# Second normalised tiles of an encoder block brought into the transposed mix by DMA transposes instead of TensorE transposes and ScalarE copies

### Which function is being tuned?

```python
def rmsnorm(x, g, eps=EPS):
    xf = x.astype(jnp.float32)
    y = xf * lax.rsqrt(jnp.mean(xf * xf, axis=-1, keepdims=True) + eps) * g.astype(jnp.float32)
    return y.astype(x.dtype)

def centred_dwconv(h, w_conv, b_conv):      # h: (B, S, C), width 3, zero padding
    hp = jnp.pad(h, ((0, 0), (1, 1), (0, 0)))
    return (w_conv[0] * hp[:, :-2] + w_conv[1] * hp[:, 1:-1] + w_conv[2] * hp[:, 2:] + b_conv)

# D_MODEL 1024, SEQ 4096, D_FF 2816
    mixed = jnp.concatenate([o_da.reshape(B, S, DA_WIDTH), o_ft], axis=-1)
    x = x + mixed @ w_out[l]
    h = rmsnorm(x, g_ffn[l])
    up = centred_dwconv(h @ w_up[l], w_conv[l], b_conv[l])
    gate, val = up[..., :D_FF], up[..., D_FF:]
    x = x + (jax.nn.silu(gate) * val) @ w_down[l]
    return rmsnorm(x, g_final)
```

### What was edited?

The eight TensorE transposes and the ScalarE copy of each tile are taken out, and their PSUM pairs leave the rotation. SyncE issues one DMA transpose per tile instead, from `xn2` straight into `mixT`, with one semaphore for every four tiles in turn. The square of tile k, which writes `xn2`, now waits until the DMA transpose of tile k-2 has landed, and the first chunk of a block waits for the DMA transposes of its tiles. In SyncE's order the first five stand behind the loads of the down weights `Wdn` and ahead of that of `gfin`; later ones stand behind the stores of y. The rows of `mixT` become 4112 elements long, with the tiles' columns starting at element 16, so the up projection addresses a flat view of it.

```diff
--- before.py
+++ after.py
@@ -61,8 +61,10 @@
         def sem(name):
             return st.enter_context(nc.semaphore(name))
 
-        mixT = sb("mixT", [128, 8, S_LEN + 4], BF16)
-        mix = mixT[:, :, 2:S_LEN + 2]
+        MP = S_LEN + 16
+        mixF = sb("mixT", [128, 8 * MP + 16], BF16)
+        mixT = mixF[:, 0:8 * MP].rearrange("p (k n) -> p k n", n=MP)
+        mix = mixT[:, :, 16:MP]
         Wout = sb("Wout", [128, KC, D], BF16)
         xA = sb("xA", [128, 4, D], F32)
         ident = sb("ident", [128, 128], BF16)
@@ -825,7 +827,8 @@
             s_y = [sem("f_y%d" % i) for i in range(NX1)]
             s_wup = [sem("f_wup%d" % i) for i in range(NW)]
             s_outp, s_x1, s_sq, s_var, s_rstd, s_xn = (sem("f_" + n) for n in ("outp", "x1", "sq", "var", "rstd", "xn"))
-            s_tr, s_h2T, s_edge = sem("f_tr"), sem("f_h2T"), sem("f_edge")
+            s_edge = sem("f_edge")
+            s_h2T = [sem("f_h2T%d" % i) for i in range(4)]
             s_up, s_ctr, s_cnv, s_silu, s_aT = sem("f_up"), sem("f_ctr"), sem("f_cnv"), sem("f_silu"), sem("f_aT")
             s_down, s_res, s_sqE, s_varE, s_rstdE, s_yn = (sem("f_" + n) for n in ("down", "res", "sqE", "varE", "rstdE", "yn"))
 
@@ -837,10 +840,6 @@
             jobs = []
             for k in range(5):
                 jobs.append(("out", k))
-                if k >= 2:
-                    jobs.append(("turn", k - 2))
-            jobs.append(("turn", 3))
-            jobs.append(("turn", 4))
             for b in range(NB):
                 for i in range(NCH):
                     for gv in range(2):
@@ -849,11 +848,7 @@
                     k = 4 * b + 5 + j
                     if k < NT:
                         jobs.append(("out", k))
-                        if j >= 1:
-                            jobs.append(("turn", k - 1))
                     jobs.append(("down", 4 * b + j))
-                    if (j == 3 or k == NT - 1) and k < NT:
-                        jobs.append(("turn", k))
             place = {job: n for n, job in enumerate(jobs)}
 
             def pair(kind, i):
@@ -863,8 +858,6 @@
             def freed(kind, i):
                 if kind == "out":
                     return s_x1, i + 1
-                if kind == "turn":
-                    return s_h2T, i + 1
                 if kind == "up":
                     return s_cnv, 2 * i + 2
                 return s_res, i + 1
@@ -874,7 +867,14 @@
                 if n >= 4:
                     e.wait_ge(*freed(*jobs[n - 4]))
 
+            def wait_turned(e, k):
+                e.wait_ge(s_h2T[k % 4], 16 * (k // 4 + 1))
+
             def f_sync(e):
+                def turn(k):
+                    e.wait_ge(s_xn, k + 1)
+                    e.dma_start_transpose(out=mix[:, :, k * 128:(k + 1) * 128], in_=xn2[k % 2][:]).then_inc(s_h2T[k % 4], 16)
+
                 def load_wup(n):
                     if n >= NW:
                         e.wait_ge(s_up, 2 * (n - NW + 1))
@@ -898,6 +898,8 @@
                 e.wait_ge(s_wdnc, 16 * 11)
                 for i in range(0, NCH, 11):
                     e.dma_start(out=Wdn[:, i:i + 11, :], in_=wdn_s[i * 128:(i + 11) * 128, :].rearrange("(i p) n -> p i n", p=128)).then_inc(s_wd, 16)
+                for k in range(5):
+                    turn(k)
                 e.dma_start(out=gfin[:], in_=gfin_d.partition_broadcast(128)).then_inc(s_gfin, 16)
                 for b in range(NB):
                     for i in range(NCH):
@@ -906,10 +908,13 @@
                             load_wup(n + 3)
                         if i in (2, 6) and b < NB - 1:
                             load_x(4 * b + 5 + (0 if i == 2 else 1))
-                    for j in range(4):
-                        store_y(4 * b + j)
-                        if j < 2 and 4 * b + 7 + j < NT:
-                            load_x(4 * b + 7 + j)
+                    for j in range(5):
+                        if j >= 1:
+                            store_y(4 * b + j - 1)
+                            if j < 3 and 4 * b + 6 + j < NT:
+                                load_x(4 * b + 6 + j)
+                        if j < 4 and 4 * b + 5 + j < NT:
+                            turn(4 * b + 5 + j)
                 for slot in range(NX1):
                     e.wait_ge(s_y[slot], 16 * len(range(slot, NT, NX1)))
 
@@ -953,14 +958,6 @@
                             ins = e.matmul(pp[:, half * 512:(half + 1) * 512], lhsT=mix[:, kc, k * 128:(k + 1) * 128], rhs=Wout[:, kc, half * 512:(half + 1) * 512], start=(kc == 0), stop=(kc == KC - 1))
                     ins.then_inc(s_outp, 1)
 
-                def turn(k):
-                    pt_k = pair("turn", k)[:, 0:512].bitcast(BF16)
-                    wait_pair(e, "turn", k)
-                    e.wait_ge(s_xn, k + 1)
-                    for kc in range(KC):
-                        ins = e.transpose(pt_k[:, kc * 128:(kc + 1) * 128], xn2[k % 2][:, kc * 128:(kc + 1) * 128], ident[:])
-                    ins.then_inc(s_tr, 1)
-
                 def down_half(b, j, half):
                     g = 4 * b + j
                     pp = pair("down", g)
@@ -978,48 +975,36 @@
                 e.wait_ge(s_wo, 16)
                 for k in range(5):
                     out_proj(k)
-                    if k >= 2:
-                        turn(k - 2)
-                turn(3)
-                turn(4)
                 e.wait_ge(s_edge, 2)
                 for b in range(NB):
                     for i in range(NCH):
                         n = b * NCH + i
                         e.wait_ge(s_wup[n % NW], 16 * (n // NW + 1))
                         if i == 0:
-                            e.wait_ge(s_h2T, min(4 * b + 5, NT))
+                            for k in range(4 * b + 1 if b else 0, min(4 * b + 5, NT)):
+                                wait_turned(e, k)
                         for gv in range(2):
                             pp = pair("up", 2 * n + gv)
                             wait_pair(e, "up", 2 * n + gv)
                             for half in range(2):
-                                col = 1 + b * 512 + half * 257
+                                col = 15 + b * 512 + half * 257
                                 for kc in range(KC):
-                                    ins = e.matmul(pp[:, 255 + half * 257:512 + half * 257], lhsT=wup[n % NW][:, gv, kc, :], rhs=mixT[:, kc, col:col + 257], start=(kc == 0), stop=(kc == KC - 1))
+                                    ins = e.matmul(pp[:, 255 + half * 257:512 + half * 257], lhsT=wup[n % NW][:, gv, kc, :], rhs=mixF[:, kc * MP + col:kc * MP + col + 257], start=(kc == 0), stop=(kc == KC - 1))
                             ins.then_inc(s_up, 1)
                     for j in range(4):
                         k = 4 * b + 5 + j
                         if k < NT:
                             out_proj(k)
-                            if j >= 1:
-                                turn(k - 1)
                         down_half(b, j, 0)
-                        if j == 3 and k < NT:
-                            turn(k)
                         down_half(b, j, 1)
-                        if j < 3 and k == NT - 1:
-                            turn(k)
 
             def f_scalar(e):
                 def square(k):
                     e.wait_ge(s_x1, k + 1)
                     if k >= 2:
-                        e.wait_ge(s_tr, k - 1)
+                        wait_turned(e, k - 2)
                     c = k % 8
                     e.activation(out=xn2[k % 2][:], in_=x1(k), func=AF.Square, accum_out=ssF[:, c:c + 1]).then_inc(s_sq, 1)
-
-                def transposed(k):
-                    e.activation(out=mix[:, :, k * 128:(k + 1) * 128], in_=pair("turn", k)[:, 0:512].bitcast(BF16).rearrange("p (k m) -> p k m", k=KC), func=AF.Copy)._wait_ge(s_tr, k + 1).then_inc(s_h2T, 1)
 
                 def final_square(g):
                     j = g % 4
@@ -1035,9 +1020,6 @@
 
                 for k in range(5):
                     square(k)
-                    if k >= 1:
-                        transposed(k - 1)
-                transposed(4)
                 e.wait_ge(s_wcv, 32)
                 for b in range(NB):
                     for i in range(NCH):
@@ -1050,11 +1032,7 @@
                         if j >= 1:
                             final_square(4 * b + j - 1)
                         if k < NT:
-                            if j >= 1:
-                                transposed(k - 1)
                             square(k)
-                            if j == 3 or k == NT - 1:
-                                transposed(k)
                     final_square(4 * b + 3)
 
             def f_vector(e):
@@ -1091,8 +1069,8 @@
                     e.scalar_tensor_tensor(out=tgv[n % 2][:, gv, :], in0=pp[:, 255:767], scalar=wcv[:, 0, ch:ch + 1], in1=tgv[n % 2][:, gv, :], op0=ALU.mult, op1=ALU.add)._wait_ge(s_ctr, 2 * n + gv + 1).then_inc(s_cnv, 1)
```

(4 more changed lines are left out.)

### What does the profiler show before the change?

How to read it: one execution, slowest core, us unless ns; L and a number is a source line. 1 busy time by engine, 2 the same in 40 slices (tenths; PEclk the granted TensorE clock), 3 DMA queues, 4 the chain that set the end, 5 groups by cost and what they waited for, 6 DMA issues and landing times. The chain is left out here.

```text
span 2388.1 us, 50981 instructions; the slowest of 8 cores (2370.8 to 2388.1 us)
## 1 busy us (share of the span) xinstructions
PE 2300.4 (96%) x20752; PEld 1602.7 (67%) x20752; DVE 1300.5 (54%) x1949; ACT 1572.7 (66%) x1945; POOL 334.4 (14%) x334
## 2 busy tenths in 40 slices
PE   5899989999999999999998999999999999999998
PEld 2444467777777777777775775858586776858584
DVE  4775324444433344466542675848475665748484
ACT  4554389999999999999996543525353444535252
POOL 2000000000000000000000221303132221313131
PEclk9999999999999999999999999999999999999999
DMA  8233253332233211332320733415242433324141
GB/s 177 85 107 89 64 41 48 48 43 40 44 48 48 43 37 40 70 63 63 68 59 21 240 102 115 151 55 184 71 161 87 147 102 132 124 97 153 52 168 45
DMA packets 143751, 210.94 MB, mean 88 GB/s; under 512 B 77296, under 2 KB 102512, under 8 KB 142064
## 3 DMA queue, kind: packets, MB, share of 16 engines
q1 hardware_dynamic: 92464, 184.08, 24.9%
q0 software_dynamic: 51056, 23.60, 8.6%
HBM read 199.78 MB, written 48.76 MB: 104 GB/s over the span
## 5 line engine op out<-in xcount | busy, mean ns | idle before, releaser
L702 ACT ACTIVATE Eb<-p 128x1024 bf16<-128x1024 f32 x1024 | 969.9, 1034 | 34.2 <-PE p L616 17.5
L640 PEld LDWEIGHTS p<-VA,Eb 128*128 128x128 bf16 x8192 | 546.6, 98 | 236.5 <-issue 17.8
L640 PE MATMUL p<-VA,Eb 128*128 128x129 bf16 x8192 | 641.7, 221 | 12.1 <-issue 7.7
L998 PE MATMUL p<-mixT,wup 128*128 128x257 bf16 x5632 | 628.0, 274 | 11.8 <-DMA wup<-wup_s 9.3
L998 PEld LDWEIGHTS p<-mixT,wup 128*128 128x128 bf16 x5632 | 546.3, 97 | 93.8 <-issue 14.1
L1034 ACT ACTIVATE tgv<-p,wcv 128x512 f32<-128x512 f32 x352 | 273.4, 777 | 254.3 <-PE p L998 254.3
L1091 DVE SCALAR_TENSOR_TENSOR tgv<-p,wcv,tgv 128x512 f32<-128x512 f32 x352 | 264.1, 750 | 94.3 <-ACT tgv L1034 94.3
L972 PE MATMUL p<-Wdn,aT 128*128 128x512 bf16 x1408 | 309.6, 379 | 0.0
L943 POOL TENSOR_TENSOR aT<-tgv 128x512 bf16<-128x512 f32 x176 | 223.7, 1271 | 424.6 <-DVE tgv L1092 424.6
L1092 DVE SCALAR_TENSOR_TENSOR tgv<-p,wcv,tgv 128x512 f32<-128x512 f32 x352 | 264.3, 751 | 12.5
L972 PEld LDWEIGHTS p<-Wdn,aT 128*128 128x128 bf16 x1408 | 136.6, 98 | 159.6
(11 more groups left out here) (173 smaller groups left out, 1955.9 us busy)
## 6 DMA issues: line engine op xcount, KB each, us to landing
wup<-wup_s SPq DMA_DIRECT2D x176, 512.0 KB, 3.4
xt<-x SPq DMA_DIRECT2D x32, 512.0 KB, 3.9
wup_s<-w_up POOLq DMA_DIRECT2D x16, 704.0 KB, 11.4
xA<-x SPq DMA_DIRECT2D x20, 512.0 KB, 4.4
y<-xA SPq DMA_DIRECT2D x20, 512.0 KB, 2.6
QB<-q_s SPq DMA_DIRECT2D x128, 64.0 KB, 2.3
y_s<-Yb SPq DMA_DIRECT2D x64, 128.0 KB, 1.8
xA<-y_s SPq DMA_DIRECT2D x16, 512.0 KB, 7.7
```

Source lines behind the costliest of these rows:

```text
L640: ins = e.matmul(bank(n, g)[:, k * 129:(k + 1) * 129], lhsT=Eb[:, si % NE, c, j * 128:(j + 1) * 128], rhs=VA[:, kt, h, :], start=(kt == 0 ...
L702: ins = e.activation(out=Eb[:, si % NE, :, :].rearrange("p c n -> p (c n)"), in_=ps[:, 0:1024], func=AF.Exp, scale=0.125)
L998: ins = e.matmul(pp[:, 255 + half * 257:512 + half * 257], lhsT=wup[n % NW][:, gv, kc, :], rhs=mixT[:, kc, col:col + 257], start=(kc == 0) ...
```

### How long did it take before?

| what | value |
|---|---|
| median of 3 runs | 2563.12 us |
| runs | 2387.83, 2738.53, 2563.12 us |
| span of the profiled execution, slowest core (core 3) | 2388.1 us (its own time among the runs: 2387.83 us) |
| spans of the eight cores in it | 2370.8 to 2388.1 us, granted clock 0.990 to 0.992 |
| TensorE matmul busy | 2300.4 us, 96% of the span |
| VectorE, ScalarE, GpSimd busy | 1300.5 us (54%), 1572.7 us (66%), 334.4 us (14%) |
| DMA | 210.94 MB, 88 GB/s mean |

### Faster or slower?

About level: a run takes 0.22% more time than it did.

The changed kernel took 2395.8 us at the median of 22 runs, the kernel before 2389.17 us at the median of 22 runs beside them. In some runs of either kernel the cores of one die were granted a lower clock and took longer, which the medians include and the ratio leaves out. The ratio is 1.0022, with a 95% interval of 1.0014 to 1.003: about 5 us slower (0.0022 x 2389), within 2%. Rows of the change are from core 0 of its trace, on such a die, and not from its slowest core; rows of the kernel before are from its slowest core, core 3.

The account below looks back on a forecast made before the run. The prediction took TensorE as the limit in the last stage. From 2388 us it took 16.5 us for transposes removed, added 24 us at the stage's start and 11 us in seven blocks: 2407 us, range 2374 to 2468 us.

Parts of the forecast that it names:

- the price of one DMA transpose: Issue to landing of one 256 KB DMA transpose: estimated at 5 to 8 us, 6.5 us used, with no row pricing it.
- Transposes off TensorE: Last stage, TensorE: one tile's eight transposes take 0.61 us on the path; 27 tiles behind the start gain 16.5 us.
- ScalarE's copies give nothing: Last stage, ScalarE: copies of 1025 ns, 27.7 us for 27 tiles, stand beside the path; removing them gains nothing.
- The start: Stage's start: transposes queue behind down weights, tiles 2 and 4 wait for buffers; first up projection about 1358 us, losing 24 us.
- Blocks: Seven later blocks: last tile's DMA transpose, 6.5 us against about 4.9 us available, loses 1.6 us each, 11 us in all.
- The warning of over 2% slower: Slow DMA transposes of 12 us: blocks lose 50 us, the start's chain another 16 us, about 2470 us; slower: 0.27.
- The fast case: DMA transposes land in 3 us and slip between the weight packets: about 2380 us.

### Why was the prediction right in direction and wrong in its sizes?

The forecast was a little slower, within 2%, at 2407 us (2374 to 2468 us), by a sum of 16.5 us gained on TensorE, 24 us lost at the stage's start and 11 us lost in the blocks: 18 us slower. The measured ratio of 1.0022 is about 5 us slower. Direction and range held, but the size was off by more than three times. All three terms were mis-sized, and one was not there at all. The step that failed is the price of one DMA transpose, taken as 6.5 us from issue to landing: it was 3.1 us at the median. That alone took away the whole loss in the blocks and a third of the chain at the start.

**The main cause of the outcome.** The change takes 12.5 us off the stretch from the first to the last up matmul (1003.7 to 991.2 us) and gives 14.3 us back ahead of it (27.7 to 42.0 us between the first output projection and the first up matmul), because the first five DMA transposes wait for 5.6 MB of down weights that SyncE has issued just before them. With those loads cut up and moved behind the first block's chunks, the first DMA transpose landed in 3.3 us instead of up to 17.7 us, the start shrank to 29.1 us, and the kernel was 9.3 +- 1.0 us faster than before. With the first five tiles transposed by TensorE as before and the other 27 by DMA, it was 10.8 +- 1.6 us faster.

**Transposes off TensorE, 16.5 us.** Right mechanism, wrong size: the sum used the busy time of the group, 0.61 us for a tile's eight matmuls. In a run of matmuls the end of one group lies under the next, and the step from the first transpose to the next matmul was 0.45 us. 27 tiles at 0.45 us are 12.2 us, and 12.5 us was measured.

**ScalarE's copies give nothing.** Right: they stood beside the path, and the gain is accounted for by TensorE's step alone.

**The start, 24 us.** The mechanism was right in each link: the first transpose held by the down weights, then tile 2, then tile 4, each with a square, root, norm and landing. The first landing came 29.7 us after the first output projection, near the forecast of 32 us (1338 - 1305.9). The failed size is the landing of one transpose: taken as 6.5 us in the chain, it was 3.1 us, so the chain took 13.6 us (1346.8 - 1333.2) and not 20 us. The loss was 14.3 us on the mean of four cores. With a buffer for each of the five tiles, and the loads left ahead, the start took 34.0 us: 8.0 us of the loss is the chain behind the hold, and 6.3 us stay.

**Blocks, 1.6 us in each of seven.** This step failed as a whole. It set an assumed landing of 6.5 us against a reserve of 4.9 us between a block's last norm and its up projection. The reserve was read rightly (4.5 us from issue to the up projection), but the landing is 3.1 us, so TensorE never waits for a transpose in a block: the profile names such a wait once in the whole run, at the start. Nothing in the trace of the kernel before was a DMA transpose, and plain transfers of twice the size that landed in 2.6 to 4.4 us were raised to 5 to 8 us for "2-byte scattering" with no row to support that; taken as they were, they would have given no loss here. The Trainium skill, "DMA: Bandwidth & Descriptors", section "Latency and other measured facts", puts the effective rate of a DMA transpose at 261 GB/s, and section "Anatomy of one DMA — SWDGE (gpsimd) path" a fixed cost of about 2.0 us on a DMA that GpSimd issues; an estimate from these two for 262,144 bytes is 3.0 us. These transposes are issued by SyncE, and their 3.1 us agrees all the same.

**With these sizes the sum** is -12.2 + 14.3 + 0 = +2.1 us, and the two stretches as measured give +1.8 us (14.3 - 12.5), or +3.2 us in a second trace of the change; about 5 us was measured (3.3 to 7.2 us by the interval). What is left, 2 to 3 us, may be the new layout of the transposed mix: alone in the kernel before it came out 1.5 +- 1.6 us slower on one chip and 2.7 +- 1.4 us slower on another, with no stretch of the last stage longer for it. Against that, the three altered kernels, which all have the new layout, left 1.1, -0.4 and 2.1 us between their spans and their two stretches (loads moved, five buffers, five tiles by TensorE). That is not settled.

**The clock follows the wait.** The mean granted clock of undisturbed dies was 0.987 with the change and 0.991 before. In four cores of each trace it was 0.77 to 0.81 against 0.87 to 0.89 from 1280 to 1360 us, and 1.00 from 1360 to 2320 us in both. On core 0 of the change it stood at 0.50 (the 1.2 GHz level) from 1330 to 1350 us, after TensorE had stopped at 1322.8 us to wait for the transposes until 1346.8 us. The lower mean therefore comes from the wait, and behind it the two kernels ran at the same clock.

**The warning of over 2% slower** asked for a landing of 12 us. It was 3.1 us at the median and 17.7 us only for the one behind the weights, so that case never came near. Its own terms (2388 - 16.5 + 24 + 50 + 16) add up to 2462 us, and not to the 2470 us that it gave. The fast case, 2380 us, had the landing of 3 us right but not that the first transposes would slip in between the weights.

### What carries over to other kernels?

When work moves from an engine to a DMA queue, look at what stands ahead of it in that queue at each place where it is issued, not only at how long it takes: here the first five of 32 tiles cost more (14.3 us) than the other 27 gave (12.5 us). Size what leaves a busy TensorE by the step between the starts of its neighbours, not by the busy time of the group. And where a buffer is freed only by a transfer's landing, one held transfer holds the work that fills the buffer again, and so the next transfers too.

### What did the runs show of the hardware?

- A DMA transpose of 128 x 1024 bf16 from SBUF to SBUF took 3.0 us at the least and 3.1 us at the median from issue to landing, and SyncE 1.24 us to issue: between the plain transfers of 512 KB in the same kernel (at the median on core 0, 2.8 to 2.9 us for the stores of y and 3.9 us for the up weights).
- A transpose issued behind two loads of 2816 KB on the same queue landed after 15.6 to 17.7 us on the eight undisturbed cores of two traces of the change, and its issue took SyncE 11.3 to 13.3 us instead of 1.24 us. The Trainium skill, "DMA: Bandwidth & Descriptors", section "Queues, rings and completion order", says that each DMA engine takes the descriptors of a ring in order. The traces are as that would have it, and with the loads gone from ahead of it the first landing took 3.3 us; none of them tells this order from a sharing of the DMA engines.
